# One GpSimd instruction instead of four for the low half of each weight tile, with four re-timed steps in the first stage

### Which function is being tuned?

```python
h = rmsnorm(x, g_mix)
q, k, v, u = split(h @ w_in)                 # 2048 x 4096
attn = diff_attend(rope(q), rope(k), v)      # the 8 sampled tokens also read a paged key/value cache
y = gelu(s5_scan(u)); y = y * sigmoid(y @ w_glu + b_glu)
x = x + concat(attn, y) @ w_out
h2 = rmsnorm(x, g_ffn)
idx, gate = top16 of the product keys per head (h2 @ w_q against sub_keys)
x = x + sum(gate * gelu(u_tab[idx] . h2) * v_tab[idx])
return rmsnorm(x, g_final), k, v, last states
```

### What was edited?

The low split of a unit is one GpSimd instruction over 128 x 2048 values instead of four over 128 x 512. In the first stage the second and third cache chunk are loaded one unit earlier, the first eight output steps and the load of their coefficients come one unit later, and ScalarE waits for the projected tile at every unit before it comes to its stores, also at the even q and k units that have no store.

```diff
 def split_lo(m, pool, u, s):
     pool.wait_ge(m.hi_done, u + 1)
-    for k in range(0, KT, KT // 4):
-        part = slice(k, k + KT // 4)
-        x = pool.tensor_tensor(m.wl[s][:, part, :], m.raw[s][:, part, :], m.wh[s][:, part, :].bitcast(F32), ALU.subtract)
-    x.then_inc(m.lo_done, 1)
+    pool.tensor_tensor(m.wl[s][:, :, :], m.raw[s][:, :, :], m.wh[s][:, :, :].bitcast(F32), ALU.subtract).then_inc(m.lo_done, 1)
...
-FIRST_CHUNKS = (9, 12, 12)
+FIRST_CHUNKS = (9, 11, 11)
 E_STORE = {7: 0, 8: 1, 10: 2, 11: 3}
-QQ_STEPS = {11: (0, 1), 12: (2, 3), 13: (4, 5), 14: (6, 7), 25: (8, 9), 26: (10, 11), 27: (12, 13), 28: (14, 15)}
-CC_LOAD = {9: 7, 26: 24}
+QQ_STEPS = {12: (0, 1), 13: (2, 3), 14: (4, 5), 15: (6, 7), 25: (8, 9), 26: (10, 11), 27: (12, 13), 28: (14, 15)}
+CC_LOAD = {10: 7, 26: 24}
...
             def store(t):
+                act.wait_ge(z_done, t + 1)
                 if t < U_U or U_K <= t < U_V:
                     if t % 2 == 1:
-                        act.wait_ge(z_done, t + 1)
                         dst, p = (m.qT, t // 2) if t < U_U else (m.kT, (t - U_K) // 2)
...
                 else:
-                    act.wait_ge(z_done, t + 1)
                     if t < U_K:
```

### What did one profiled run look like?

The page is one execution under the profiler, slowest core; times in us unless marked ns, Lnnn a source line. Parts: engine busy times, 40 slices in busy tenths (PEclk is TensorE's granted clock), DMA queues, the critical chain, the costliest instruction groups (busy, mean ns, idle before and its releaser), DMA issues. The chain is left out here.

```text
span 3721.4 us, 58700 instructions
## 1 busy us (share of the span) xinstructions
PE 3522.1 (95%) x22848; PEld 3325.7 (89%) x22848; DVE 1960.1 (53%) x3904; ACT 1067.2 (29%) x1164; POOL 2106.8 (57%) x1691
## 2 busy tenths in 40 slices
PE   7999987779997999999999999997999999999997
PEld 7978854448997999999999999997999999999997
DVE  6832234135004997864454445443666666666663
ACT  4111132243223232333333333332222222222222
POOL 4533316003444457776666666664777777777772
PEclk9999989999998999999999999998999999999998
DMA  4598878562322235777777677767877877777882
GB/s 150 189 346 310 337 293 283 180 239 114 113 91 81 79 109 206 279 270 274 274 294 279 263 274 295 278 264 288 294 292 291 299 299 294 288 297 297 296 297 95
DMA packets 257548, 910.83 MB, mean 245 GB/s; under 512 B 98353, under 2 KB 131634, under 8 KB 179378
## 3 DMA queue, kind: packets, MB, share of 16 engines
q1 hardware_dynamic: 170642, 558.22, 42.0%
q0 software_dynamic: 36864, 268.45, 17.5%
q10 hardware_dynamic: 49888, 82.24, 6.2%
HBM read 828.34 MB, written 78.12 MB: 244 GB/s over the span
## 5 line engine op out<-in xcount | busy, mean ns | idle before, releaser
L125 POOL TENSOR_TENSOR wl<-raw,wh 128x512 fp32r<-128x512 f32 x1288 | 1754.9, 1394 | 1178.9 <-ACT wh L119 1178.4
L119 ACT ACTIVATE wh<-raw 128x2048 fp32r<-128x2048 f32 x324 | 620.6, 1916 | 2081.7 <-PE acc L1820 721.2
L1818 PE MATMUL acc<-vh,wh 128*128 128x392 f32 x2048 | 704.1, 344 | 36.1 <-DVEq L1869 21.4
L1481 PE MATMUL acc<-hh,wh 128*128 128x392 f32 x2048 | 710.0, 347 | 3.8 <-POOL wl L125 3.8
L1482 PE MATMUL acc<-hl,wh 128*128 128x392 f32 x2048 | 698.3, 341 | 0.0
L1819 PE MATMUL acc<-vl,wh 128*128 128x392 f32 x2048 | 696.4, 340 | 0.0
L1483 PE MATMUL acc<-hh,wl 128*128 128x392 f32 x2048 | 696.2, 340 | 0.0
L1820 PE MATMUL acc<-vh,wl 128*128 128x392 f32 x2048 | 695.6, 340 | 0.0
L141 PE MATMUL acc<-hh,wh 128*128 128x256 f32 (+1 forms) x1952 | 556.9, 285 | 4.9 <-DVE tt L398 2.3
L142 PE MATMUL acc<-hl,wh 128*128 128x256 f32 (+1 forms) x1952 | 551.5, 283 | 0.0
L143 PE MATMUL acc<-hh,wl 128*128 128x256 f32 (+1 forms) x1952 | 550.1, 282 | 0.0
(11 more groups left out here) (331 smaller groups left out, 3812.3 us busy)
## 6 DMA issues: line engine op xcount, KB each, us to landing
raw<-units SPq DMA_DIRECT2D x324, 1024.0 KB, 4.8
kr<-cache_k SPq DMA_DIRECT2D x128, 512.0 KB, 6.8
vr<-cache_v SPq DMA_DIRECT2D x128, 512.0 KB, 6.2
expert_acts<-ast ACTq DMA_DIRECT2D x128, 196.0 KB
expert_gates<-gs ACTq DMA_DIRECT2D x14, 1792.0 KB, 6.5
a<-expert_acts SPq DMA_DIRECT2D x32, 784.0 KB
g<-expert_gates SPq DMA_DIRECT2D x32, 784.0 KB
output_steps<-qo ACTq DMA_DIRECT2D x16, 288.0 KB, 8.1
```

What stands on the lines that cost most here:

```text
L119: act.activation(m.wh[s][:, :, :], m.raw[s][:, :, :], ACT.Copy).then_inc(m.hi_done, 1)
L125: x = pool.tensor_tensor(m.wl[s][:, part, :], m.raw[s][:, part, :], m.wh[s][:, part, :].bitcast(F32), ALU.subtract)
L1481: pe.matmul(o, m.wh[s][:, k, :], m.hh[:, k, NA:T], start=(k == 0), stop=False)
L1818: pe.matmul(o, m.wh[s][:, 4 * e + d, :], vh[gg][:, e, :], start=(e == 0), stop=False)
```

### How fast was the old version?

| quantity | before |
|---|---|
| median of 3 runs | 3722.76 us |
| the profiled execution | 3723.21 us, span 3721.4 us |
| granted TensorE clock, mean of the span | 0.981 |
| TensorE matmul busy | 3522.1 us (95%) |
| VectorE busy | 1960.1 us (53%) |
| ScalarE busy | 1067.2 us (29%) |
| GpSimd busy | 2106.8 us (57%) |
| low split, `wl<-raw,wh` 128x512, x1288 | 1754.9 us, mean 1394 ns |
| high split, `wh<-raw` 128x2048, x324 | 620.6 us, mean 1916 ns |

### What happened to the run time?

The kernel now needs 0.54% more time.

The change made the kernel slower: 3741.47 us median of 4 runs (3737.15 to 3747.69), against 3722.03 us before, a ratio of 1.0054 (95% interval 1.0038 to 1.0069), so about 19.4 us. The profiled execution after took 3737.37 us (span 3735.6 us).

A forecast was written before the change was run, and what follows sets the result against it. TensorE was taken to bound the expert stages. The last stage's 25 us less 6 us gave +19 us, with -3 to +8 us for the first stage's steps: 3742 us predicted, 3711 to 3785 in 8 of 10 cases.

The forecast's parts named there:

- A merged split saves little, and that off the path: Expert stages: merging four GpSimd instructions of 5.04 us together saves little, as some 1.5 us of each unit are spare.
- VectorE waits for the end of the running GpSimd instruction: Where VectorE meets the low split: with one instruction of 5 us, VectorE would wait up to 5 us.
- 31 groups at 0.8 us are 25 us, less 6 us: Last stage: later subtractions cost 0.8 us in each of 31 groups, less 6 us of TensorE's saved waits and restarts: +19 us.
- a collision of both instructions: Last stage: a full collision of both VectorE instructions with the split would cost 2 us a group, 62 us.
- The moved loads and steps of the first stage stay inside slack: First stage: moved loads and output steps meet only 6.8 us of key waits; with ScalarE's extra wait, -3 to +8 us.
- ScalarE's extra wait comes after its split and costs nothing: First stage: ScalarE's added wait follows its split; counted with the moved loads and output steps, together -3 to +8 us.
- The strongest way to the other side: the collisions slip past each other: Last stage: collisions are avoided, only the saved waits remain, and the time is 3713 us; faster was given 0.22.

### Why the total was right and its parts were not

**Main cause.** The 19.4 us (3722.03 to 3741.47 us) have two sources. A cache load was moved ahead of a weight load in the first stage, and VectorE waits longer for the longer GpSimd instruction in the last stage. With the cache load alone put back the kernel took 3729.24 us, 12.2 us less; with four instructions put back in the last stage alone 3732.15 us, 9.3 us less; with both 3724.09 us, 17.4 us less, a ratio to before of 1.0007 (0.9995 to 1.0019). The two put back singly give 21.5 us, so each size is good to a few us only.

**The forecast total, 3742 us, was met, but by two errors of opposite sign.** It put about 19 us on the last stage and between -3 and +8 us on the first. The runs put 5 to 9 us on the last stage and 6 to 12 us on the first.

- *A merged split saves little, and that off the path.* Right. An undisturbed split went from 5.04 to 4.62 us, and GpSimd's sum fell by 239.5 us; TensorE gained only the 4.6 us of waits on the split in the last stage.
- *VectorE waits for the end of the running GpSimd instruction.* Right for one instruction. After the change, VectorE's two instructions from SBUF to SBUF (the multiplication and the subtraction) ended 1.64 to 1.65 us behind a split's end where the split had begun first, and took up to 6.22 us. Where they had begun first they took 1.78 or 1.79 us and the split paid, with up to 5.98 instead of 4.62 us. With two instructions of 2.36 us for a split, a subtraction that began just behind the first took 4.00 us in all. Between short instructions VectorE need not get its turn: in the kernel before, one subtraction that began 0.16 us ahead of four short ones waited through all four and took 6.83 us.
- *31 groups at 0.8 us are 25 us, less 6 us.* Mis-sized, and the step that failed in the last stage. The forecast charged each of the 31 groups. In the trace after, most groups come by turns: one in which the subtraction, mostly with the multiplication, waits for the split, then one in which both begin first and take 1.78 or 1.79 us. Both were blocked in 14 groups, the subtraction alone in 3, neither in 14; the likely reason, not tested, is that a blocked group shifts the gate load and the splits against each other. TensorE's waits on the sums grew by 11.6 us (9.9 to 21.5) while the 4.6 us on the split went, and the stage's matmuls took 1136.8 us where four instructions gave 1130.2 to 1131.7. That is 5.1 to 6.6 us of the traces; by the medians four instructions in the last stage gave 9.3 us back, and 5.2 us where the cache load had been put back too (3729.24 to 3724.09 us). So with the saved waits taken off, the 17 blocked groups cost 5 to 9 us, not 19; a collision of both instructions, for which the forecast had 2 us a group, was far cheaper. That the re-timing would soften the collisions was foreseen; how much was not.
- *The moved loads and steps of the first stage stay inside slack.* Wrong. The forecast looked at the wait for cache keys (6.8 us before, 3.8 us after) and not at what the moved load would hold back. SyncE issues in order and the cache load must wait for earlier stores: that wait grew from 12.4 to 24.9 us and stood ahead of one more weight load. ScalarE waited 26.3 us for those weights, TensorE 6.26 us for their split. With the split in four instructions and only the first stage re-timed, the same wait was 6.8 us and the kernel took 3730.45 us; the end of the first stage moved from 475.1 to 482.7 us in both, and with the cache load back it lay between 471.9 and 477.0 us in three kernels. The granted clock dropped with it: a mean of 0.92 and 0.94 of 2.4 GHz in the two windows of 24 us around that stop, 1.00 there before; in the window behind them it was 0.98, and 0.93 before. The moved output steps did not cost but gain, once the split was merged: without them the kernel with the merged split took 3734.15 us, with them and the cache load at its old place 3729.24 us.
- *ScalarE's extra wait comes after its split and costs nothing.* No run isolates it. With it kept and the cache load put back the first stage ended at 471.9, 475.3 and 477.0 us in three kernels, against 475.1 us before, so no cost of it shows.
- *The strongest way to the other side: the collisions slip past each other.* With one instruction it came in 14 of 31 groups, too few to pay. With two in the last stage it came near the forecast of 3713 us: 3715.17 us, with the cache load put back, 0.9978 of before (0.9969 to 0.9988). There the subtraction ran undisturbed in 18 of 31 groups, the multiplication still mostly waited (3.54 us on the median), and the stage's matmuls took 1122.9 us.

**What stays open.** The merged split alone, on the old first stage, took 3734.15 us; there the first stage lost 7.5 us to a collision of its own (eight instructions of 4 columns, 5.48 us instead of 1.14, TensorE waiting 7.3 us). The re-timed steps alone, with the split in four, took 3730.45 us. Over the kernel before, which had 3722.39 us beside them, these are 11.8 and 8.1 us, which happens to add up to about the 19.4 us. But each of the two lost 7.5 to 7.6 us in the first stage, and the whole change lost 7.6 us there once, so the parts do not add up by stages. A wait of 7.1 us early in the expert stage appeared with the merged split, but also one of 5.0 us with four instructions and the steps re-timed, and that stage took 1217.9 us before and 1219.6 to 1220.7 us in all profiles since. In the trace after the wait stands behind the same kind of collision (two VectorE instructions that take 1.22 us undisturbed took 5.17 and 5.51 us beside splits, and ScalarE waited 12.8 us, 6.0 us before, for the end of that work ahead of its next high split); no run isolates it.

### What carries over to other kernels?

Splitting an instruction on an engine off the path can be worth its fixed cost when another engine must wait for its end: ask who meets it, who begins first, and not only how long it takes. A load moved earlier in an in-order queue is judged by what stands behind it, and by the wait that it carries in its own front: find the next load that the busy engine needs. A stage with buffers and loads that follow each other re-times itself after a collision, so a cost per meeting is not to be multiplied by the number of groups without a look at how often they still meet.

### What did the runs show of the hardware?

- Eight VectorE instructions of 128x4 took 5.48 us instead of 1.14 us when a GpSimd instruction of 4.50 us ran beside them: their small size did not protect them.
- With four GpSimd instructions of 1.26 us in a row, VectorE mostly got its turn after one (2.64 us median), but twice in 31 groups it took 6.30 and 6.83 us and ended 1.65 us after the last of the four. In the second case its record starts 0.16 us ahead of the first of the four. With pieces put back in the last stage, four or two, the same came twice in 31 groups in each of four more kernels (5.92 to 6.90 us). All ten splits followed an indirect gather of GpSimd's without a wait; where the first piece had waited for ScalarE, VectorE got its turn after the piece that ran, and it passed undisturbed even where its record started only 0.03 to 0.20 us ahead. Why the wait matters is not shown. The Trainium skill, SBUF — State Buffer, "Who interferes with whom", gives the shared port to the instruction that issues first, for its whole length; by these starts the trace differs in the cases without a wait, and the measurement decides; whether the start of a record is the moment of issue is not shown.
- Two instructions of 128x1024 for each split were better than four of 128x512 or one of 128x2048 in the same stage: 1122.9 against 1130.2 and 1136.8 us of matmuls.
